# First norm of a two-block kernel: squares in places of their own, the first token half summed on GpSimd, and the sums and the spread at other places of TensorE's order

### What is the reference?

```python
def _rmsnorm(x, gain):
    xf = x.astype(jnp.float32)
    y = xf * lax.rsqrt(jnp.mean(xf * xf, axis=-1, keepdims=True) + NORM_EPS)
    return (y * gain.astype(jnp.float32)).astype(x.dtype)

h = _rmsnorm(x, norm_mix[layer])
proj = h @ w_in          # 1024 x 4096
q, f, i, g = jnp.split(proj, 4, axis=-1)
```

### What does the change do?

The squares get 16 places of their own (`first_sq`, 32 KB per partition that are free at this time), so ScalarE waits for nobody and makes three of them ahead of the second token half: one behind the first high part, two behind the eighth. GpSimd adds up the first token half's eight squares in seven additions between its split of unit 1 and that of unit 2, each waiting for the square and for its own addition before. VectorE adds up the second half's in seven additions behind the last low part; the adds between the low parts and the clearing of `sq_sum` are gone. VectorE raises `norm_sum` when both sums are there. On TensorE the sums stand behind product four, ahead of the wait for unit 2's split, and the spread stands after four of product five's eight tiles.

```diff
+        first_sq = place("first_sq", [P, 2 * KT, HALF], at=at_r1 + 32 * KB)
+        sq_added_g = sem("sq_added_g")
@@ gpsimd, behind the split of units 0 and 1
+            for n in range(1, KT):
+                pool.wait_ge(sq_ready, n + 1)
+                if n > 1:
+                    pool.wait_ge(sq_added_g, n - 1)
+                nc.gpsimd.tensor_tensor(sq_sum[:, 0], sq_sum[:, 0] if n > 1 else first_sq[:, 0], first_sq[:, n],
+                                        ALU.add).then_inc(sq_added_g, 1)
             split_units(2, U_OUT1 + 2)
@@ tensor
             tiles(1, 1, 0, range(KT)).then_inc(prod, 2)
+            pe.wait_ge(tables_in, 16 * 3)
+            norm_sums(T_NORM0, 1)
             pe.wait_ge(w_split, 3)
             tiles(0, 0, 0, range(KT // 2), into=early_product)
-            pe.wait_ge(tables_in, 16 * 3)
-            norm_sums(T_NORM0, 1)
-            tiles(0, 0, 0, range(KT // 2, KT - 1), into=early_product)
             norm_spread(T_NORM0 + 1, 1)
-            tiles(0, 0, 0, [KT - 1], into=early_product).then_inc(prod, 1)
+            tiles(0, 0, 0, range(KT // 2, KT), into=early_product).then_inc(prod, 1)
@@ vector
-            nc.vector.memset(sq_sum[:], 0.0)
-            def add_first(n):
-                if n:
-                    dve.wait_ge(sq_added, n)
-                else:
-                    dve.drain()
-                add_squares(n // KT, n % 4, sq_sum, n + 1).then_inc(sq_added, 1)
+            def add_first(k):
+                dve.wait_ge(sq_ready, KT + k + 1)
+                if k > 1:
+                    dve.wait_ge(sq_added, k - 1)
+                nc.vector.tensor_tensor(sq_sum[:, 1], sq_sum[:, 1] if k > 1 else first_sq[:, KT], first_sq[:, KT + k],
+                                        ALU.add).then_inc(sq_added, 1)
             for k in range(KT):
                 low_part(x_in, k, 1, 0, G_MIX1, KT + k + 1)
-                add_first(k)
@@ the calls behind: add_first(KT), add_first(KT + 1), add_first(n) for n to 2 * KT before
+            add_first(1), add_first(2), add_first(k) for k to KT
             dve.drain()
+            dve.wait_ge(sq_added_g, KT - 1)
             dve.sem_inc(norm_sum, 1)
@@ scalar
             def first_square(n):
-                if n >= 4:
-                    act.wait_ge(sq_added, n - 3)
-                nc.scalar.activation(work[:, n % 4], x_in[:, n % KT, tokens(n // KT)], ACT.Square).then_inc(sq_ready, 1)
+                nc.scalar.activation(first_sq[:, n], x_in[:, n % KT, tokens(n // KT)], ACT.Square).then_inc(sq_ready, 1)
+            AHEAD = 3
```

More of the change, by code:

```diff
@@ L1433, in _ @@
             nc.vector.tensor_tensor(lb[:, 2], lb[:, 2], lb[:, 3], ALU.mult)
-            add_first(KT)
+            add_first(1)
             dve.drain()
             nc.vector.tensor_tensor(lb[:, 3], lb[:, 2], lb[:, 2], ALU.subtract)
-            add_first(KT + 1)
+            add_first(2)
             dve.drain()
             nc.vector.tensor_scalar(lb[:, 4], lb[:, 3], -1.0, 1.0, ALU.mult, ALU.add)
-            for n in range(KT + 2, 2 * KT):
-                add_first(n)
+            for k in range(3, KT):
+                add_first(k)
             dve.drain()
+            dve.wait_ge(sq_added_g, KT - 1)
             dve.sem_inc(norm_sum, 1)
@@ L2298, in _ @@
                 high_part(x_in, k, 0, G_MIX1)
+                if k == 0:
+                    first_square(0)
+            for n in range(1, AHEAD):
+                first_square(n)
             act.wait_ge(lb_step, 1)
@@ L2303, in _ @@
                 high_part(x_in, k, 1, G_MIX1)
-                first_square(k)
-            for n in range(KT, 2 * KT):
+                first_square(AHEAD + k)
+            for n in range(AHEAD + KT, 2 * KT):
                 first_square(n)
```

### What does the profiler show before the change?

One profiled execution on the slowest core, in us unless ns is written; L12 is line 12 of the kernel. 1 busy time (PEld: TensorE's weight loads), 2 busy tenths in 40 slices (PEclk: granted clock), 3 DMA queues, 4 the chain that ended last, 5 costly groups with the idle time before them and its releaser, 6 DMA issues.

```text
span 2307.4 us, 32377 instructions
## 1 busy us (share of the span) xinstructions
PE 2284.4 (99%) x10840; PEld 1901.5 (82%) x10840; DVE 1594.0 (69%) x2247; ACT 815.4 (35%) x1330; POOL 1100.7 (48%) x1256
## 2 busy tenths in 40 slices
PE   8999999999999999999999999999999999999998
PEld 6888888888888888888888888888888888888886
DVE  6666766756778777776666666545687777777766
ACT  4233333324544434443430002002453444344432
POOL 4322222244565566555543334444556655665561
PEclk9999999999999999999999999999999999999998
DMA  4101010124264556355312111111335645564553
GB/s 146 46 28 37 28 36 28 37 73 146 91 210 141 177 182 208 137 182 183 110 55 73 37 37 37 46 46 46 101 137 183 208 134 186 182 204 135 189 193 136
DMA packets 56966, 264.87 MB, mean 115 GB/s; under 512 B 6960, under 2 KB 8112, under 8 KB 39600
## 3 DMA queue, kind: packets, MB, share of 16 engines
q1 hardware_dynamic: 55872, 262.10, 33.3%
q10 hardware_dynamic: 1008, 1.62, 0.2%
HBM read 206.03 MB, written 57.67 MB: 114 GB/s over the span
## 4 chain that ended last, share of the span: by engine, by line
PE 89%; DVE 4%; DVEq 3%; ACT 2%; issue 1%; DMA 0%; POOL 0%; SPq 0%; ACTq 0%; POOLq 0%
PE prod_ps L719 13%; PE prod_ps L721 13%; PE prod_ps L720 13%; PE prod_ps L976 7%; PE prod_ps L978 7%; PE prod_ps L977 7%; PE side_ps L978 6%; PE side_ps L977 6%; PE side_ps L976 6%; PE side_ps L856 2%; PE side_ps L772 2%; PE side_ps L778 2%; DVEq L1890 1%; PE side_ps L786 1%; PE side_ps L796 1%
## 5 line engine op out<-in xcount | busy, mean ns | idle before, releaser
L719 PE MATMUL prod_ps<-operand_hi,w_hi 128*128 128x512 f32 x1336 | 533.3, 399 | 3.9 <-DVE operand_lo L1410 2.2
L721 PE MATMUL prod_ps<-operand_hi,w_lo 128*128 128x512 f32 x1336 | 522.4, 391 | 0.0
L720 PE MATMUL prod_ps<-operand_lo,w_hi 128*128 128x512 f32 x1336 | 521.1, 390 | 0.0
L556 POOL CAST w_hi<-w_raw 128x1024 fp32r<-128x1024 f32 x82 | 87.7, 1070 | 669.7 <-PE prod_ps L721 645.4
L560 POOL TENSOR_TENSOR w_lo<-w_raw,w_hi 128x256 fp32r<-128x256 f32 x328 | 313.2, 984 | 6.6
L719 PEld LDWEIGHTS prod_ps<-operand_hi,w_hi 128*128 128x128 f32 x1336 | 251.5, 188 | 57.1 <-POOL w_lo L686 4.0
L721 PEld LDWEIGHTS prod_ps<-operand_hi,w_lo 128*128 128x128 f32 x1336 | 251.0, 188 | 53.9
L720 PEld LDWEIGHTS prod_ps<-operand_lo,w_hi 128*128 128x128 f32 x1336 | 251.6, 188 | 48.3
L590 POOL TENSOR_TENSOR w_lo<-w_raw,w_hi 128x256 fp32r<-128x256 f32 x168 | 151.2, 919 | 144.5 <-ACT w_hi L2486 144.5
L590 POOL TENSOR_TENSOR w_lo<-w_s,w_hi 128x256 fp32r<-128x256 f32 x168 | 129.3, 773 | 155.4 <-ACT w_more_hi L2494 127.6
L1816 DVE TENSOR_TENSOR x_res<-prod_ps,x_res 128x512 f32<-128x512 f32 x130 | 89.3, 687 | 101.4 <-PE prod_ps L978 100.0
(11 more groups left out here) (365 smaller groups left out, 5415.0 us busy)
## 6 DMA issues: line engine op xcount, KB each, us to landing
w_raw<-stream SPq DMA_DIRECT2D x202, 512.0 KB, 3.7
x_park<-x_res SPq DMA_DIRECT2D x45, 1024.0 KB, 6.9
x_res<-x_park SPq DMA_DIRECT2D x45, 1024.0 KB, 6.8
swapped<-op_park SPq DMA_DIRECT2D x39, 1024.0 KB, 4.9
op_park<-swapped SPq DMA_DIRECT2D x6, 1024.0 KB, 7.1
x_in<-x_t SPq DMA_DIRECT2D x16, 256.0 KB, 5.3
x_res<-x_t SPq DMA_DIRECT2D x8, 512.0 KB, 4.5
out_t<-x_res SPq DMA_DIRECT2D x16, 256.0 KB, 2.1
```

The source lines that it names most:

```text
L556: nc.gpsimd.tensor_copy(w_hi[:, slot], w_raw[:, slot]).then_inc(high_made, 1)
L719: nc.tensor.matmul(into, w_h, a_h, start=(k == 0), stop=False)
L720: nc.tensor.matmul(into, w_h, a_l, start=False, stop=False)
L721: last = nc.tensor.matmul(into, w_l, a_h, start=False, stop=(k == KT - 1))
```

### What were the times without the change?

| | us |
|---|---|
| median of 3 runs (lowest to highest) | 2307.68 (2307.64 to 2309.12) |
| the profiled execution's own time | 2309.18 |
| its span, from the first to the last instruction | 2307.4 |
| TensorE busy in it | 2284.4 |
| VectorE, ScalarE, GpSimd busy in it | 1594.0, 815.4, 1100.7 |

### Faster or slower?

Run time stayed within half a per cent, up by 0.24%.

| | before | after |
|---|---|---|
| median (lowest to highest), 10 runs each, us | 2307.66 (2306.98 to 2309.12) | 2313.79 (2311.94 to 2314.70) |
| ratio, 95% interval | | 1.0024 (1.0016 to 1.0032) |
| the profiled execution: time, span, us | 2309.18, 2307.4 | 2312.98, 2311.2 |
| TensorE busy, us | 2284.4 | 2285.9 |

The changed kernel takes 6.1 us more. The forecast was 2.6 us more. The measured median lies 0.5 us above the range (2305.2 to 2313.3) and above the bound of 0.2% that the chances used (2312.3), though its interval takes that bound in. The ratio in the table is worked out over all the runs, whose means lie 5.7 us apart; the medians alone would make it 1.0027. By the ratio, 1.0024 times 2307.68, the result is 2313.2, at the upper end of the range.

The account below looks back on a forecast made before the run. TensorE, busy 2284.4 of 2307.4 us, was taken as the bound. Later sums +1.2, moved matmuls and starts +2.8, take-out wait -1.6, slow clock and rounding +0.2 made +2.6: 2307.68 became 2310.3, range 2305.2 to 2313.3.

Parts of the forecast that it names:

- the bound of 0.2% that the chances used: Whole kernel: slower by over 0.2% means above 2312.3 us, chance 0.14; within 0.2% had 0.84.
- Turns: VectorE's low parts and GpSimd's 512-column adds alternate, one instruction each, at 1.70 us a pair; chance 0.60.
- The last low part: VectorE's low part 7 of unit 1 ends at 28.1, against about 26.2 before.
- Product three waits at its last tiles: TensorE in product three: tiles 6 and 7 wait about 1 us each for low parts.
- T: Start of the sums on TensorE: forecast 37.9, 1.2 us later than the 36.70 of before.
- The idle ahead of it: TensorE waits some 3.4 us at the sums after product four; 3 us or more was a named sign.
- No wait ahead of product six: TensorE's 1.56 us wait for the take-out goes, covered by product five's last twelve matmuls.
- The slow clock: 1.2 GHz level in product five behind the sums: costs 1.6 us instead of 1.1, bounds 0 and 3.2.
- X: Start of product six on TensorE: forecast 48.2, against 45.54 before.
- the step that took a microsecond of X for a microsecond of the kernel: A delay of product six's start passes fully into kernel time: +2.6 us of X gives 2310.3.
- it loses more: Rival: each GpSimd/VectorE turn costs both full durations, 1.97 us; +4.6 to +6, 2312.3 to 2314 us; chance 0.14.
- It gains: Rival: GpSimd yields to VectorE, low parts keep 1.13 us, product six starts at 42.5; 2304.7 us; chance 0.13.

Follow-up runs that it names:

- the second execution: The changed kernel, unedited, profiled once more: 2314.17 us.
- numbers 1: Changed kernel with TensorE's order of before (sums after four tiles of product five, spread after seven), GpSimd's adds kept: +2.46 us against before, ratio 1.0009.
- 3: Changed kernel with all fourteen adds on VectorE, none on GpSimd, and TensorE's order of before: -0.73 us against before, ratio 0.9995.
- 7: As 3, with the spread after six tiles of product five instead of seven: -2.15 us against before, ratio 0.9992, median 2306.19.
- number 4: Changed kernel without GpSimd's seven adds; VectorE makes one in their place, six squares are left out of the sum: -0.49 us against before, ratio 0.9998.
- number 10: Kernel before with the spread after six of product five's tiles instead of seven: -0.57 us against before, ratio 0.9997.
- 5: Changed kernel with eight more 128x512 matmuls ahead of the sums, partly filling TensorE's wait: +4.13 us against before, ratio 1.0018.
- 6: Changed kernel with GpSimd adding 256 of each square's 512 tokens and VectorE the other 256: +2.96 us against before, ratio 1.0013.
- 9: Changed kernel with all fourteen adds on VectorE, none on GpSimd, keeping the new TensorE order: +2.15 us against before, ratio 1.0010.
- 2: Kernel before with only TensorE's new order (sums behind product four, spread after four tiles of product five): +3.63 us against before, ratio 1.0015.
- the second of before: The kernel before, unedited, profiled once more: 2308.23 us.

### Why was the prediction right in kind and short in size?

**Turns: right.** 1.70 us were forecast for a pair, 1.67 measured. The Trainium skill's rule (SBUF — State Buffer, section "SBUF: two separate sides"), read as holds of the full duration, asked for 1.97; the rows have turns, as it says, but shorter than the sum of the two. The last low part ends at 28.05 in the second execution, where forecast (28.1), and at 29.04 in the other. Product three waits at its last tiles: three times 0.72 us instead of twice about 1, and in the second execution twice 0.73.

**T: right within 0.7 us.** 37.22 and 37.70 for 37.9. The idle ahead of it, 3.4 us in the forecast, came only in the second execution (3.18); in the other product four ended 1 us later than forecast, and TensorE waited 1.71 us, less than the 3 us named as a sign.

**No wait ahead of product six: right.** The 1.56 us went, in both executions.

**The slow clock: the term that was too small.** The step said 1.6 us, with an upper bound of 3.2 if the slow clock also covered the stretch before. It did. From T to X it took 11.44 us (11.45 in the second execution) instead of 8.7 + 1.6 = 10.3: the sums 2.41 instead of 1.78, and the first twelve matmuls 5.27 instead of 2.72, together 3.18 us; the spread and the last twelve took 0.35 less than forecast, because the 1.39 us of the spread in the earlier trace rows lay in the slow stretch of before itself, and 0.1 for starts was not needed. So X is 48.66 and 49.15 instead of 48.2. I gave the slow clock the length it has in the earlier trace rows, though TensorE there had waited only 0.26 us, as its row of before shows:

```profile
36.70 1.92 PE L796 MATMUL side_ps<-ones,sq_sum 128*128 128x1 f32 x16 [0.26 <-DVEq L1442]
```

The experiments show that the idle matters, but not how much slow clock a given idle brings. With no wait there was no low clock at all there (numbers 1, 3 and 7); near 0.3 us it went both ways: before (0.26 and 0.24) and number 4 (0.31) show one low stretch of 3.4 us, number 10 (0.23) none. With 1.35 and 2.72 us (5 and 6) there was one stretch and the sums took 1.92 us; with 1.71, 2.77 and 3.18 us (after, 9 and after again) 6.8 us; with 4.05 us (2) 10.2 us, from within the idle on. So 2.72 us brought less than 1.71 us did. What decides besides the idle stays open. (The bounds of 0 and 3.2 us for the slow clock give X from 46.6 to 49.8 in the prediction's own sum, +1.1 to +4.3 us and not +1.2 to +4.4; nothing hangs on that.)

**From X to the median: the larger missing part.** X moved by 3.1 to 3.6 us, 0.5 to 1.0 more than forecast; the median moved by 6.1, so the other 2.5 to 3 us of it lie elsewhere. What missed is the step that took a microsecond of X for a microsecond of the kernel and one profiled execution for what before always does. Two things are seen in it. First, time minus X is 2263.64 and 2262.73 in the two executions of before, 2264.32 and 2265.02 in those of after, and between 2262.9 and 2265.1 in the other kernels: what comes behind X differs by up to 2.4 us. Part of it belongs to the change: at three places far behind X, told of in the last section, TensorE loses 1.2 us in both executions of after and in numbers 1, 4 and 5, and in none of the other eight executions. That also bears on the medians of numbers 1, 4 and 5, which are higher than X alone would have them. The rest differs from execution to execution, and I did not find its cause. Second, both profiled executions of before had a low stretch behind the sums, and I took that to be what before always does. The mean clock of its other runs speaks against it: of 80 runs of before beside the experiments, 29 have a mean clock of 0.998 and a median of 2307.34, while the 34 with 0.997 have 2308.53, the 16 with 0.996 have 2308.70, and one has 0.995. The profiled one has 0.996. One run of after in ten has 0.997, none more. A stretch of 3.4 us takes 0.0007 off the mean, and the one that ends every profiled execution (8.5 to 12.0 us within the span) 0.0018 to 0.0026; so a mean of 0.998 leaves no room for a stretch at the sums, while 0.997 goes either way (the profiles of numbers 1, 3 and 10 have it without such a stretch, the second of before with one). So in at least a third of its runs before seems to do without a slow stretch that the changed kernel pays for in both of its profiles. That is argued from the mean clocks; no profiled execution of before shows it. It fits that in all ten rows of the table the median stands higher against before than X does against 45.54, by 0.3 to 3.0 us. That my sum set the two slow stretches off against each other (1.6 against 1.1) was thus too kind to the change. Of the 2.5 to 3 us, 1.2 are thus seen at the three places; where the remaining 1.3 to 1.8 come from stays open.

**The rivals.** What came has the price of "it loses more" (2312.3 to 2314), by half of its mechanism: not the turn of 1.97 us, but the slow clock that covers the sums too. That the price fits is luck: X went up by 3.1 to 3.6 us, not by the 4.6 to 6 of that rival, and the rest came from behind X. "It gains" fell with the turns, as experiment 4 shows by taking them away.

### What carries over to other kernels?

An engine that idles is no free helper if its instructions take turns with the engine that is being relieved: here seven adds that VectorE could make in 0.6 us each put product six 2.6 us later on GpSimd, though it had ten idle microseconds for them. Keep work that doesn't depend on a late sum ahead of that sum in TensorE's order; putting the sum first costs the wait, and the slow clock behind the wait on everything that was moved. And where a forecast sets one slow stretch off against another, look first at whether the kernel before has its own in all of its runs.

### What I had not expected of the hardware

Beside GpSimd a VectorE add of 256 columns takes 0.96 us instead of 0.41: what VectorE loses beside a GpSimd add goes by the instruction, not by its columns (0.55 for the half add, 1.23 - 0.74 = 0.49 for a low part twice as wide).

Three places far behind the change cost TensorE 1.2 us in the five executions of kernels where VectorE makes 7 or 8 adds in the first norm (after twice, experiments 1, 4 and 5), and in none of the eight where it makes 14 or 16 (before twice, experiments 2, 3, 6, 7, 9 and 10). The first is a stop without a wait in its row, here before:

```profile
1694.00 0.39 PE L978 MATMUL prod_ps<-operand_hi,w_lo 128*128 128x512 f32 x1
1694.23 0.39 PE L976 MATMUL side_ps<-xop_hi,w_hi 128*128 128x512 f32 x1
```

and after:

```profile
1697.16 0.39 PE L985 MATMUL prod_ps<-operand_hi,w_lo 128*128 128x512 f32 x1
1697.65 0.50 PE L983 MATMUL side_ps<-xop_hi,w_hi 128*128 128x512 f32 x1
```

The pitch is 0.49 us instead of 0.23, and that of the next matmul 0.34 instead of 0.23: 0.37 us in all. The second is a wait for a stage of ScalarE, 0.78 to 0.80 us in the eight executions, as in this row of before:

```profile
1714.34 0.49 PE L976 MATMUL prod_ps<-xop_hi,w_hi 128*128 128x512 f32 x1 [0.79 <-ACT stage L2565]
```

and 1.23 to 1.27 us in the five, as in this row of after:

```profile
1718.37 0.49 PE L983 MATMUL prod_ps<-xop_hi,w_hi 128*128 128x512 f32 x1 [1.26 <-ACT stage L2574]
```

The third, another 0.35 us, is like the first, at 2200.31 before and 2204.59 after (`side_ps<-wino_hi,w_hi`). No instruction of the change runs at any of them. Why the one goes with the other wasn't tried.
